# Experts, overflow blocks, combination and the next norm in one block of a two-layer encoder step

### What does this kernel compute?

```python
# per layer, mixer first, then the experts
shift, scale, gate = ada_modulation(c, ada_w, ada_b)
h = rmsnorm(x, norm_w) * (1 + scale) + shift
y = hier_moe(h, ...)            # below
x = x + gate * y
# the next mixer starts with its own norm:
h = rmsnorm(x, norm_w') * (1 + scale') + shift'
# after the last layer: y = rmsnorm(x, final_norm_w)

def expert_block(xb, e):        # a block of up to 128 tokens of expert e
    return (silu(xb @ w1[e]) * (xb @ w3[e])) @ w2[e]
# hier_moe: rows of h are gathered by expert, and
return jnp.zeros((T, D)).at[row_tok].add(yb * row_w[:, None])
```

### What was edited?

One block, `phase_moe`, holds the experts, the overflow loop, the combination and the norm that follows (after layer 1: the final norm). The routing computes one list of rows instead of two, and a weight for each slot; it also zeroes `yrow`, which now has one row per token. ScalarE multiplies an expert's output by the slot's weight as it leaves PSUM, and the indirect DMA adds it into `yrow`. Each such write waits for the one before. The combination loads one row per token. The norm's factor is applied by a product with a diagonal matrix, which also transposes, and scale and shift are applied per feature on the transposed tile, half by ScalarE and half by VectorE. Residual rows and gates are loaded while the last units are multiplied.

```diff
@@ phase_route
+            @block.sync
+            def _(sp):
+                sp.wait_ge(zero_set, 1)
+                for t in range(NT):
+                    sp.dma_start(io["yrow"][t * P:t * P + width(t), :], zero[0:width(t), :]).then_inc(zero_out, 16)
+                sp.wait_ge(zero_out, 16 * NT)
...
+                pe.wait_ge(bw_ready, 1)
+                for i in range(2 * NT):
+                    last = nc.tensor.matmul(pws[:], pos[:, i, :], bw[:, i, :], start=i == 0, stop=i == 2 * NT - 1)
+                last.then_inc(w_done, 1)
...
+                v.tensor_tensor(bw[:], hit[:], every(tw[:].rearrange("p i t -> p (i t)").unsqueeze(2), NB), ALU.mult).then_inc(bw_ready, 1)
...
-                ch(v.tensor_copy(rt.put[:], who[:]))
...
+                ch(v.tensor_copy(rt.rows[:], who[:]))
+                dve.wait_ge(w_done, 1)
+                ch(v.tensor_copy(rt.w[:], pws[:]))
@@ phase_experts -> phase_moe: SyncE
-                g.stream(sp, base + len(order))
+                g.stream(sp, base + units)
...
+                sp.wait_ge(unit_done, units - 4)
+                for t in range(NT):
+                    if t == NT - 1:
+                        sp.wait_ge(unit_done, units - 2)
+                    sp.dma_start(xt[0:width(t), t, :], x_source(g, s, t)).then_inc(xt_here[t], 16)
+                for c in range(2):
+                    sp.dma_start(gate[:, c, :], bcast_rows(io["mod"][s, c, 2 * D:3 * D])).then_inc(gate_here, 16)
...
+                sp.wait_ge(unit_done, units)
+                blocks(sp, body)
+
+                sp.wait_ge(rows_done, 1)
+                for t in range(NT):
+                    sp.dma_start(yt[0:width(t), t, :], io["yrow"][t * P:t * P + width(t), :]).then_inc(yt_here[t], 16)
@@ GpSimd
                 def put(e):
-                    pool.indirect_dma_start(out=io["yrow"], out_offset=bass.IndirectOffsetOnAxis(ap=rt.put[:, e:e + 1], axis=0),
-                                            in_=y[:, e % 2, :], in_offset=None,
-                                            bounds_check=2 * TOK - 1, oob_is_err=False).then_inc(y_out[e % 2], 16)
+                    if e:
+                        pool.wait_ge(y_out[(e - 1) % 2], 16 * ((e - 1) // 2 + 1))
+                    pool.indirect_dma_start(out=io["yrow"], out_offset=bass.IndirectOffsetOnAxis(ap=rt.rows[:, e:e + 1], axis=0),
+                                            in_=y[:, e % 2, :], in_offset=None, compute_op=ALU.add,
+                                            bounds_check=TOK - 1, oob_is_err=False).then_inc(y_out[e % 2], 16)
...
+                blocks(pool, body)
+                pool.wait_ge(y_ready, NE)
+                put(NE - 1)
                 for b in range(2):
                     pool.wait_ge(y_out[b], 16 * NE // 2)
+                pool.sem_inc(rows_done, 1)
@@ TensorE, after the experts
+                blocks(pe, body)
+
+                if not last_layer:
+                    for t in range(NT):
+                        w = width(t)
+                        pe.wait_ge(dg_ready, t + 1)
...
+                        for k in range(KT):
+                            last = nc.tensor.matmul(tp[:, t % 2, k, 0:w], xt[0:w, t, k:D:KT], dg[0:w, t % 2, 0:w], start=True, stop=True)
+                        last.then_inc(tp_done, 1)
@@ ScalarE
-                        nc.scalar.copy(y[:, (e - 1) % 2, :].rearrange("p (a n) -> p a n", a=2), py[:]).then_inc(y_ready, 1)
+                        nc.scalar.activation(y[:, (e - 1) % 2, :].rearrange("p (a n) -> p a n", a=2), py[:], ACT.Identity,
+                                             scale=rt.w[:, e - 1:e]).then_inc(y_ready, 1)
...
+                blocks(act, body)
+
+                def factor(t):
+                    w = width(t)
+                    r = rs[0:w, t:t + 1]
+                    act.wait_ge(xt_ready, t + 1)
+                    ch(nc.scalar.activation(yt[0:w, t, :], xt[0:w, t, :], ACT.Square, accum_out=ss[0:w, t:t + 1]))
+                    ch(nc.scalar.activation(r, ss[0:w, t:t + 1], ACT.Ln, scale=1.0 / D, bias=g.eps[0:w, :]))
+                    ins = nc.scalar.activation(r, r, ACT.Exp, scale=-0.5)
+                    ins.then_inc(rs_ready, 1)
+
+                def diagonal(t):
...
+                    nc.scalar.activation(dg[0:w, t % 2, 0:w], g.c(K_ID, w, w), ACT.Identity, scale=rs[0:w, t:t + 1]).then_inc(dg_ready, 1)
+
+                def modulate(t):
+                    w, c = width(t), int(t == NT - 1)
+                    act.wait_ge(tp_done, t + 1)
+                    for k in range(KT - ACT_K, KT):
+                        last = nc.scalar.activation(hT[:, k, t * P:t * P + w], tp[:, t % 2, k, 0:w], ACT.Identity,
+                                                    scale=fcol[:, 1, c, k:k + 1], bias=fcol[:, 0, c, k:k + 1])
+                    last.then_inc(ha_done, 1)
+
+                nc.scalar.preload_act_table_set(LN_EXP)
...
@@ VectorE, after its experts and its overflow loop
+                def add(t):
+                    w, c = width(t), int(t == NT - 1)
+                    dve.wait_ge(yt_here[t], 16)
+                    ch(nc.vector.tensor_tensor(yt[0:w, t, :], yt[0:w, t, :], gate[0:w, c, :], ALU.mult))
+                    dve.wait_ge(xt_here[t], 16)
+                    nc.vector.tensor_tensor(xt[0:w, t, :], xt[0:w, t, :], yt[0:w, t, :], ALU.add).then_inc(xt_ready, 1)
+
+                def modulate(t):
...
+                    for k in range(KT - ACT_K):
+                        last = nc.vector.tensor_scalar(hT[:, k, t * P:t * P + w], tp[:, t % 2, k, 0:w], fcol[:, 1, c, k:k + 1],
+                                                       fcol[:, 0, c, k:k + 1], ALU.mult, ALU.add)
+                    last.then_inc(hd_done, 1)
+
+                def finish(t):
                     w = width(t)
+                    dve.wait_ge(nw_here, 16)
+                    dve.wait_ge(rs_ready, t + 1)
+                    nc.vector.scalar_tensor_tensor(xt[0:w, t, :], xt[0:w, t, :], rs[0:w, t:t + 1], nw[0:w, :],
+                                                   ALU.mult, ALU.mult).then_inc(fin_ready, 1)
...
                 for t in range(NT):
+                    add(t)
+                    if last_layer and t:
+                        finish(t - 1)
+                    elif not last_layer and t >= 2:
+                        modulate(t - 2)
```

More of the change, by code:

```diff
@@ L329, in built @@
     def built(g, *args):
-        build(g, *args)
+        kept = build(g, *args)
         g.end_phase()
+        return kept
     return built
@@ L522, in bcast_rows @@
     return ap.partition_broadcast(n)
[L525 to L604, removed]
@@ L1917, in __init__ @@
         self.logits = sb("logits", [P, NT, NL])
-        self.take = sb("take", [P, NB], I32)
-        self.put = sb("put", [P, NB], I32)
-        self.w = sb("route_w", [P, 2, NT])
+        self.rows = sb("rows", [P, NB], I32)
+        self.w = sb("slot_w", [P, NB])
         self.more = sb("more", [P, NOV + 1], I32)
@@ L2059, in _, with phase_moe @@
                 g.done(ch, "dve")
 @phase
-def phase_experts(g, l, rt):
+def phase_moe(g, l, rt, c_h):
     nc, io = g.nc, g.io
-    base = N_MOE[l]
+    base, s, last_layer = N_MOE[l], 2 * l + 1, l == 1
     order = expert_units()
     index = {unit: u for u, unit in enumerate(order)}
+    units = len(order)
     BUFS, AHEAD = 6, 3
     with ExitStack() as ctx:
-        sb = lambda n, sh, dt=F32: ctx.enter_context(nc.sbuf_tensor(f"ex{l}_{n}", sh, dt))
-        ps = lambda n, sh: ctx.enter_context(nc.psum_tensor(f"ex{l}_{n}", sh, F32))
+        sb = lambda n, sh, dt=F32, c=ctx, side="left": c.enter_context(nc.sbuf_tensor(f"ex{l}_{n}", sh, dt, side=side))
@@ L2076, in phase_experts @@
         sem = lambda n: g.semaphore(f"ex{l}_{n}")
[L2077 to L2082, removed]
+        with ExitStack() as c_a:
+            x = sb("x", [P, 2, D], F32, c_a)
+            xh, xl = (sb(n, [P, 2, KT, P], F32R, c_a) for n in ("xh", "xl"))
+            wl, wh = (sb(n, [P, BUFS, UNIT], F32R, c_a) for n in ("wl", "wh"))
+            y = sb("y", [P, 2, D], F32, c_a)
+            sg, gm = (sb(n, [P, DE], F32, c_a) for n in ("s", "gm"))
+            gh, gl = (sb(n, [P, DE // P, P], F32R, c_a) for n in ("gh", "gl"))
@@ new lines, in phase_moe @@
+        with ExitStack() as c_b:
+            sb("under_x", [P, 2, D], F32, c_b)
+            more_s, more_g = (sb(n, [P, DE // P, CAP], F32, c_b) for n in ("more_s", "more_g"))
+            more_y, more_x = (sb(n, [P, D], F32, c_b) for n in ("more_y", "more_x"))
+            more_xT = sb("more_xT", [P, KT, CAP], F32, c_b)
+            late = sb("late", [P, 2 * NT + 2, D], F32, c_b)
+            more_w = [sb(f"more_w{i}", [P, 2 * UNIT], F32, c_b) for i in range(3)]
+        hT = sb("hT", [P, KT, TOK], F32, c_h)
@@ L2083, in phase_experts @@
+        weights = (io["moe_w1"][l], io["moe_w3"][l], io["moe_w2"][l])
+        xt, gate, yt = late[:, 0:NT, :], late[:, NT:NT + 2, :], late[:, NT + 2:2 * NT + 2, :]
```

(191 more changed lines are left out.)

256 lines of the change are left out of this document (50 added, 206 removed).

### What does the profiler show before the change?

The page is one execution under the profiler, slowest core; times in us unless marked ns, Lnnn a source line. Parts: engine busy times, 40 slices in busy tenths (PEclk is TensorE's granted clock), DMA queues, the critical chain, the costliest instruction groups (busy, mean ns, idle before and its releaser), DMA issues. The chain is left out here.

```text
span 2384.6 us, 33429 instructions
## 1 busy us (share of the span) xinstructions
PE 1989.2 (83%) x13496; PEld 1648.4 (69%) x13496; DVE 1589.9 (67%) x1745; ACT 1227.7 (51%) x1370; POOL 213.5 (9%) x278
## 2 busy tenths in 40 slices
PE   3699966776759999999991778898679999999990
PEld 2699946766748888888881535557658888888870
DVE  3154155547568888888883316764568898898884
ACT  2135321222248778777771314441157777777762
POOL 0121101200011111111110000000011111111100
PEclk7899998997879999999996798988779999999995
DMA  9454304255249999999995140005169999999964
GB/s 335 139 186 142 107 11 147 95 207 177 111 163 355 366 374 376 375 380 370 364 339 199 54 175 1 1 1 173 76 220 372 367 369 367 363 369 369 370 262 178
DMA packets 160283, 560.52 MB, mean 235 GB/s; under 512 B 34189, under 2 KB 40362, under 8 KB 126978
## 3 DMA queue, kind: packets, MB, share of 16 engines
q1 hardware_dynamic: 139714, 538.14, 61.1%
q0 software_dynamic: 20416, 20.22, 2.5%
HBM read 556.84 MB, written 50.70 MB: 255 GB/s over the span
## 5 line engine op out<-in xcount | busy, mean ns | idle before, releaser
L2236 DVE TENSOR_TENSOR ex_wl<-ring,ex_wh 128x2048 fp32r<-128x2048 f32 x384 | 867.9, 2289 | 112.1 <-ACT ex_wh L2191 112.1
L2191 ACT CAST ex_wh<-ring 128x2048 fp32r<-128x2048 f32 x384 | 712.5, 1910 | 0.0
L242 PE MATMUL ex_p<-ex_wh,ex_xh 128*128 128x512 f32 x1024 | 414.1, 404 | 8.3 <-DVE ex_xl L2241 8.3
L242 PE MATMUL ex_p<-ex_wl,ex_xh 128*128 128x512 f32 x1024 | 402.1, 393 | 0.0
L242 PE MATMUL ex_p<-ex_wh,ex_xl 128*128 128x512 f32 x1024 | 401.5, 392 | 0.0
L242 PEld LDWEIGHTS ex_p<-ex_wh,ex_xh 128*128 128x128 f32 x1024 | 194.5, 190 | 46.0 <-DVE ex_xl L2241 9.9
L242 PEld LDWEIGHTS ex_p<-ex_wl,ex_xh 128*128 128x128 f32 x1024 | 193.9, 189 | 42.6
L242 PEld LDWEIGHTS ex_p<-ex_wh,ex_xl 128*128 128x128 f32 x1024 | 194.5, 190 | 36.7
L242 PE MATMUL ex_py<-ex_wh,ex_gh 128*128 128x512 f32 x512 | 201.0, 393 | 2.8 <-DVE ex_gl L2257 2.8
L242 PE MATMUL ex_py<-ex_wl,ex_gh 128*128 128x512 f32 x512 | 200.8, 392 | 0.0
L242 PE MATMUL ex_py<-ex_wh,ex_gl 128*128 128x512 f32 x512 | 200.5, 392 | 0.0
(11 more groups left out here) (437 smaller groups left out, 3472.4 us busy)
## 6 DMA issues: line engine op xcount, KB each, us to landing
ring<-in_moe_w SPq DMA_DIRECT2D x384, 1024.0 KB, 7.3
ring<-in_ada_w SPq DMA_DIRECT2D x24, 2048.0 KB, 9.9
ring<-in_ab_w_in SPq DMA_DIRECT2D x7, 2048.0 KB, 8.8
cb_y<-yrow SPq DMA_DIRECT2D x16, 512.0 KB, 9.7
xres<-x SPq DMA_DIRECT2D x12, 512.0 KB, 2.6
x<-xres SPq DMA_DIRECT2D x12, 512.0 KB, 9.6
ring<-in_ab_w_out SPq DMA_DIRECT2D x2, 2048.0 KB, 10.6
ring<-in_mla_w_out SPq DMA_DIRECT2D x2, 2048.0 KB, 13.8
```

Source lines behind the costliest of these rows:

```text
L242: ins = nc.tensor.matmul(out, a, b, start=first and n + m == 0, stop=last and n == len(terms) - 1 and m == 2)
L2191: nc.scalar.copy(part(wh, u), g.view(base + u)).then_inc(hi_ready, 1)
L2236: nc.vector.tensor_tensor(part(wl, u), g.view(base + u), part(wh, u).bitcast(F32), ALU.subtract).then_inc(lo_ready, 1)
```

### How fast was the old version?

| what | value |
|---|---|
| time, median of 3 runs (lowest, highest) | 2382.73 us (2382.71, 2383.18) |
| the profiled execution's own time | 2386.43 us |
| its span | 2384.6 us |
| granted TensorE clock, mean | 0.909 of full speed |
| busy: TensorE, VectorE, ScalarE, GpSimd | 1989.2, 1589.9, 1227.7, 213.5 us |
| combination, VectorE per tile of tokens: weigh and add, gate, residual | 1.28, 1.23, 1.22 us |
| norm, VectorE per tile: scale, shift | 1.28, 1.23 us |
| norm, ScalarE per tile: squares, copy of the transposed tile | 1.25, 1.01 us |
| routing, last VectorE wait, on TensorE's slot products | 3.3 us |

### What happened to the run time?

The kernel now needs 1.9% less time.

The kernel after takes 2340.08 us (median of 4 runs, 2339.02 to 2340.65), the kernel before, on the same chip, 2382.95 us (2382.71 to 2383.5). The ratio is 0.9814, with a 95% interval of 0.98 to 0.9828: 42.9 us or 1.8% less, clear of the scatter. The forecast was 2336 us, with 2320 to 2362. The profiled execution has a span of 2337.8 us against 2384.6, so 46.8 us are to be found in the two traces.

What follows compares the result with a forecast made beforehand. TensorE was taken to bound the experts and serial stretches the time around them; 2382.7 us less 52 saved there, plus 5 of costs, gave 2336 us, likely range 2320 to 2362.

Steps and rivals of the forecast that it cites:

- The estimate of the two stretches: Serial time behind the experts: 32 us saved from layer 0's last scatter to projection, 20 us from layer 1's to the end.
- The landing of the last scatter: After each layer's last expert: 8 us until the scatter has landed, 1 to 2 more for adding.
- The costs: Slot weights late by about 1.5 us per routing, 3 us in all, plus 2 us allowed for adding scatters in the experts.
- The feared way out: In the experts, adding slows scatters until weight loads fall behind: 106 us lost against 50 saved, about 2437 us; slower 0.07.
- The strongest case against: Adding scatters grow their half of the 5.1% DMA share fivefold in the experts: about 2437 us; chance of slower 0.07.
- the ring: Weight units loaded by DMA into six slots during the experts; before the change no engine waits for them.
- The slack of six slots: Weight loading in the experts: a unit lands in 7.3 us while six slots give about 15.

### Why was the prediction right?

**The main cause.** The kernel is 42.9 us faster (2382.95 to 2340.08) because the two serial stretches behind the experts, from the last scatter to the next projection and to the end, got shorter by 54.1 us in the traces: from 68.7 to 36.7 us after layer 0, from 53.7 to 31.5 us after layer 1. About half of it is order. With the eight overflow tests, the loads of residual rows and gates, and the norm put back in series behind the last scatter, the kernel lost 29.5 us (ratio to before 0.9938 instead of 0.9814), and its stretches grew by 28.4 us. Each alone cost 11.4, 9.5 and 9.3 us, and 8.6, 11.5 and 8.1 us of stretch. Both add up in total, though not in each layer by itself.

**The other half** is read from the traces, and was not run by itself. With the three put back, the first combining operation comes 16.6 and 17.2 us after the last scatter, where it came 24.8 and 24.6 before: 15.6 us. The first loads of layer 1 behind the last scatter (2330.91 before, 2322.70 with the three put back) show where:

```profile
2347.18 0.82 SPq L2414 DMA_DIRECT2D cb_gate<-mod  x2
```

```profile
2332.95 0.82 SPq L2103 DMA_DIRECT2D ex_late<-mod  x2
```

They are issued after 16.3 us before and after 10.2 us with the three put back (layer 0: 16.5 and 9.6), 12.9 us sooner in both layers, although the adding scatter lands 2 us later (4.6 instead of 2.6 us). The eight tests are in both. What is gone is two block ends per layer and the start of two blocks. The other 2.7 us lie between these loads and the first combining operation, where half the expert rows are loaded. From there on 7.0 us (to the projection) and 3.1 us (to the end) are left, of which VectorE's weighing, 1.28 us for each of five tiles, is the largest part that can be named: 6.4 us per layer before other things hide some of it.

**The estimate of the two stretches held.** It was 32 and 20 us, and 31.9 and 22.2 were measured. That it held so closely is in part luck, as two errors of its pieces cancel: the first combining operation came some 6 us sooner than put, both layers together, and what follows it took 4.1 us longer. The first combining operation was put 12 to 13 us after the last scatter; it came after 10.6 and 8.4 us. The landing of the last scatter was put at 9 to 10 us with the adding, near what a scatter takes beside the weight loads (medians of 7.5 us writing and 9.8 us adding); with few loads beside it, it took 6.7 and 4.6 us. From there to the projection 23.5 us were put, and 26.2 measured. The missing term is TensorE. The norm's products with a diagonal were not costed, and they pace layer 0's norm. These are the groups of the kernel after between 1284 and 1305 us (busy, mean ns of one, idle before), and then that of the transposes before:

```profile
L2280 PE MATMUL ex_tp<-ex_dg,ex_late 128*128 128x128 f32 (+1 forms) x80 | 19.7, 416 | 17.3 <-ACT ex_dg L2361 17.3
...
L2441 DVE TENSOR_SCALAR ex_hT<-ex_tp,ex_fcol 128x128 f32<-128x128 f32 (+1 forms) x20 | 6.4, 385 | 7.0 <-PE ex_tp L2280 7.0
```

```profile
L603 PE MATMUL tp<-cst,x 128*128 128x128 f32 (+1 forms) x40 | 8.2, 371 | 61.5 <-DVE x L592 61.5
```

The product with a diagonal of float32 is recorded as two matrix instructions where the transpose is one: 80 and 19.7 us instead of 40 and 8.2 us for five tiles, 3.9 us a tile. Part of the transposes ran at another clock, so the levels are held apart here, first the products of one tile at a granted clock of 0.50 and at 1.00, then the transposes of one tile at 0.50 and at 1.00 (busy times with counts of PE and PEld, clock, DMA share, GB/s):

```profile
1284.06:1287.90 3.84, 3.84 (x16) 3.84 (x17) 0.50 0.53 207
1292.00:1295.80 3.80, 3.80 (x16) 3.80 (x17) 1.00 0.35 140
```

```profile
1322.30:1324.20 1.90, 1.90 (x8) 1.57 (x8) 0.50 0.00 0
1329.87:1330.72 0.85, 0.85 (x8) 0.76 (x7) 1.00 0.00 0
```

So the products take twice as long as the transposes at the lower level and over four times as long at the full one, where they gain nothing; why is open. VectorE waits for them 7.0 us. ScalarE follows close behind: squares, factor, diagonal and its half of the modulation keep it busy 3.5 us a tile, so quicker products alone would give back at most some 0.4 us a tile (an estimate from these two numbers). The end was late by 2.7 us, less than the early start gave back. In layer 1 the stretch from the first combining operation to the end was 1.4 us longer than put; the final norm waited 1.9 us for its weights, the last of the loads.

**The costs were undersized: 5 us were forecast, 13.2 were there.** The forecast took 1.5 us per routing for the slots' weights; each took 3.1 us. The second set of slot products is as long as the first, 4.5 us, and beside it VectorE has only five small operations. The timeline of the kernel after:

```profile
663.90 4.49 PE L1891 MATMUL rt_pw<-rt_blk,rt_pos 128*128 128x40 f32 x20 [9.40 <-DVE rt_pos L1983]
...
668.19 4.47 PE L1896 MATMUL rt_pws<-rt_bw,rt_pos 128*128 128x40 f32 x20
...
672.76 0.20 DVE L2000 COPY slot_w<-rt_pws 128x40 f32<-128x40 f32 x1 [3.15 <-PE rt_pws L1896]
```

And 2 us were allowed for the experts, for the adding scatters. The experts lost 5.9 us, for another reason: ScalarE's output operation takes 1.116 us with a scale per row instead of 1.017, and each expert's period grew from 17.80 to 17.90 us. With the scatters writing instead of adding the period stayed at 17.90; with the plain copy back it fell to 17.85 and 17.83. It was wrong to see only TensorE, busy 100% in the profile's windows, as the limit of this loop: ScalarE and VectorE are in order on a chain from the output of an expert through the next tokens' and weights' splits to the gate product, for which TensorE waits. In the kernel after, TensorE starts the transposes of the gated product 0.36 us after the instruction before them (median of 64) where it was 0.26 us before; with the plain copy it was 0.28. That the output operation acts by this chain is read from these numbers and the order of the operations; that it sets the period is shown by the plain copy.

The Trainium skill, page "ScalarE: Activation LUTs", section "What ACT_TABLE_LOAD costs", says that each per-row operand of a ScalarE activation adds about 93 ns. The rows agree: 1116 against 1017 ns with one such operand more.

**The feared way out did not come.** The strongest case against was that adding through DMA would starve the ring: a fivefold cost. Adding raised the queue's share from 5.1 to 7.6% and the landing of a weight unit from 7.3 to 9.6 us, and ScalarE waited for a unit 2.0 us in 350, where it never waited before. The slack of six slots took it, but not much is left: with the plain copy, in which an expert takes 0.07 us less, the waits were 6.4 us, and two experts among them took 0.6 us longer together.

**Part of the profiled gain is luck.** 46.8 us are between the two profiled executions, 42.9 between the medians; 3.5 us came before the first changed phase and 3.2 us in the two last experts, both where the granted clock was higher (0.99 for 0.91, 1.00 for 0.89). By the medians the gain was 42.9 us where about 47 were forecast: the undersized costs took 8.2 us more than allowed, the stretches gave back 2.1 more than put, and the rest is clock and drift between executions.

### What carries over to other kernels?

Where a stage's last results pass through a write, a block end, some tests, loads and a reduction before the next can start, price that stretch as one chain: here half of 54 us came back by order alone, with no operation removed. Weights per row that move onto an engine's existing operation are not free: multiply the extra by the number of turns of the loop, also when another engine is shown as always busy. A float32 transpose that is made to scale as well took twice the instructions and two to four times the time here, so ask whether TensorE has that time where it stands.

### What did the runs show of the hardware?

- An adding indirect DMA is dearer than a writing one, with little harm here: GpSimd's issue of one takes 1.58 us instead of 1.01 (64 scatters, mean), the queue's share of the rings is 7.6% instead of 5.1%, and with no other load in flight (layer 1) the last scatter lands after 4.6 us instead of 2.6 and the first operation on the result starts 1.9 us later.
- The Trainium skill, page "DMA: Bandwidth & Descriptors", section "Rules for kernel authors", says that an accumulate reads its destination and writes it later with nothing holding the bytes between, and asks to wait for the earlier DMA's semaphore. The kernel after has such a wait before each scatter. No run here leaves it out, so no run shows the loss; its cost in steady state is put at nothing, an estimate, since an output comes every 17.90 us and a scatter lands 9.8 us after its issue (median of 850 to 1200 us) and at most 10.7.
- In one kernel the last expert took 15.7 us in one layer and 14.1 us in the other, and the mixer of layer 1 took 376.5 to 384.7 us in kernels that do not differ there, longer where the granted clock was lower. For differences below 10 us here, a ledger by stage says more than the span.
- The last scatter of layer 0 landed after 6.7 us in the kernel after, that of layer 1 after 4.6 us, and that of layer 0 also after 4.6 us in the kernel with the norm behind all adds, which is the same up to there:

```profile
ex_late<-mod SPq DMA_DIRECT2D x2, 512.0 KB, 9.1
yrow<-ex_y,rows POOLq DMA_INDIRECT x1, 6.7
```

  The two gate loads in this view, issued 4.7 and 4.2 us ahead of the scatter, landed up to 5.5 us behind its issue. With the norm moved they had landed by 3.9 us, in layer 1 they had landed 1.5 us ahead of the scatter, and with these loads moved behind the scatter it landed after 4.7 us. So loads that are put early can meet the scatter that they were to make room for. That they alone delayed it is not shown: with the last loads landing 4.0 us behind it, in the kernel with the tests moved, it landed after 5.0 us.
